# Four RWKV norm items between the output tiles, and halves taken out of PSUM by VectorE: a hybrid encoder layer on one Trainium2 core

## The chip, the cores and the metric

The kernel runs on 1 core of a Trainium2 chip. The metric is the device time of one execution in microseconds (us), the median of several runs. PE is TensorE (PEld its weight loads), DVE VectorE, ACT ScalarE, POOL GpSimd, SP SyncE, whose queue issues most DMAs.

## The reference

One encoder layer over 1536 tokens (1024 and 512), width 1024, all float32. An input projection feeds two mixers, RWKV-7 (8 heads of 64) and HGRN2 (4 heads of 128, a gated linear recurrence in chunks of 32), each in both directions of time. Then, per token:

```python
y_a = (((y - mean) * rsqrt(var + eps)) * lnx_w + lnx_b + bonus * v) * g      # RWKV, per head
y_b = o * rsqrt(mean(o * o) + eps) * gnorm_w * silu(gate)                    # HGRN, per head
x   = x + concat([y_a, y_b]) @ w_out
h2  = rms_norm(x, norm2_w)
x   = x + hier_moe(h2)        # router: 1 of 4 groups, 2 of 8 experts in it
out = rms_norm(x, final_norm_w)
```

## The kernel before

The program has several stages with a barrier of all engines between them. The change lies in one, `mix_hgrn_project_out`, from 1234 to 1699 us of the profiled execution. It runs four kinds of work on 12 tiles of 128 tokens:

- **The HGRN scan**, steps c = 0 to 11, each in both directions d. On PE: `scores` (64 small matmuls), `turn_k` (transposes of k), `out` (the step's output, in the PSUM bank `ps_o`), `grow` (the state's growth, in `ps_k`, which `turn_k` also uses). On DVE: `prep` (four scalings of the next keys and queries, L2279 to L2289), the mask on the scores (L2297), the state's update (L2306, four instructions) and, from c = 4 on, the add of the other direction (L2320).
- **12 RWKV items** k, tile `FINISHED[k]`: `r_sum` adds the two directions on GpSimd (L1930), `n_sq` squares on ACT (L2190), `n_ss` reduces and scales on DVE (L2326, L2329) with a root on ACT, `n_inv` inverts and multiplies on DVE (L2339, L2346), `n_wide` transposes on PE into the bank `ps_x` (L2121), from where ACT scales into `y` (four instructions, L2211), and `r_gate` adds the bonus and multiplies by the gate on DVE (L2351, L2353).
- **12 HGRN items**, the same steps for the other half of the heads: the square on ACT (L2194), the sum on PE into the bank `ps_y` (L2113), mean on DVE (L2333), root, inverse, a broadcast on ACT (L2204), the transpose into `ps_x` on PE, and on DVE the product out of `ps_x` and the gate (L2359, L2363).
- **12 output tiles** n: `half` multiplies by `w_out` in two halves of 512 columns (PSUM `ps_out`, two banks, one tile at a time), `x1` adds the residual on DVE (for n < 6 as two adds, L2369 and L2370), ACT squares x1 with a row sum (L2226), `msq` takes mean and root, `h2n` normalises on DVE (L2384, L2386), `turn` transposes h2 in two halves through `ps_x` to `h2T` (copied by ACT, L2235), `routed` multiplies by the router (L2157, into `ps_y`). For every second tile `choose`, `rank`, `weigh` and `place` sort tokens to experts.

For the first EARLY = 6 tiles the RWKV part of the product is made ahead: `r_half` on PE (L2130), `r_evict` copies each half to SBUF on ACT (L2217), into the tile's own place in `y` and a spare one, `r_add` adds the residual x there on GpSimd (L1935, L1936), and `x1` later adds this to the HGRN part. Each tile's x lies in one of three `work` buffers, loaded by `load_x` (L1984).

The order on every engine is written out once: `fillers()` makes a list of the small steps, each with a cost and a due time, and `schedule()` walks over the scan's steps and pours fillers into the gaps between them, up to a budget of 2.0 a gap for the first five steps and 6.0 after, a filler with due time t not before step t. All five engines walk the same list, each doing its own part, and each runs its part in order, waiting on semaphores. SP's part are the loads: `r_next` loads the next item's y, a slice of w_out or of x, and once the empty slots and the small router weights; `load_g` loads gates into two buffers used in turn.

Before, the list has all 12 RWKV items, one after the other, then HGRN item 0, and then, for n = 0 to 11, HGRN item n + 1 around output tile n. The waits that matter are in `r_half`, `x1`, `n_sq`, `n_ss` and `n_wide`; `Marks` and `Bank` count events (`at`, `ago`: after that event; `free`, `full`, `done`: states of a PSUM bank's use).

Of the kernel before, what the change touches and what calls it, by code (L numbers as in the profile page):

```python
# [15 lines left out]
ALU = mybir.AluOpType  # L16
# [3 lines left out]
P = 128  # L20
# [100 lines left out]
class Kernel:  # L121
# [1530 lines left out]
    def mix_hgrn_project_out(self):  # L1652
# [9 lines left out]
        UNITS = ITEMS + TILES  # L1662
# [3 lines left out]
        with ExitStack() as ctx:  # L1666
# [55 lines left out]
            act_r = Marks(self.sem("o_act_rwkv_half"), "half1 half0")  # L1722
            pool_x = Marks(self.sem("o_pool_residual"), "low high")
# [20 lines left out]
            is_r = lambda k: k < ITEMS  # L1744
# [28 lines left out]
            def fillers():  # L1773

                out = []
                for i in range(ITEMS + 5):
                    if 0 <= i - 6 < EARLY:
                        out.append(("r_evict", (i - 6, 0), 0, -1))
                    if 0 <= i - 7 < EARLY:
                        out.append(("r_add", (i - 7,), 0, -1))  # L1780
                    if 0 <= i - 8 < EARLY:
                        out.append(("r_load", (i - 8,), 0, -1))
                    if 0 <= i - 5 < EARLY:
                        out.append(("r_half", (i - 5, 1), 3.5, -1))
                    for name, k, cost in (("r_sum", i + 1, 0), ("n_inv", i - 2, 0), ("r_next", i, 1.0), ("n_sq", i, 0),
                                          ("n_ss", i - 1, 0.9), ("n_wide", i - 3, 1.1), ("r_gate", i - 4, 0)):
                        if 0 <= k < ITEMS:
                            out.append((name, (k,), cost, -1))
                    if 0 <= i - 5 < EARLY:
                        out.append(("r_evict", (i - 5, 1), 0, -1))  # L1790
                        out.append(("r_half", (i - 5, 0), 3.5, -1))
                ready = lambda n: max(FINISHED[n], mirror(FINISHED[n])) if n < TILES else 0

                def norm(name, n, cost=0.0):
                    if n < TILES:
                        out.append((name, (ITEMS + n,), cost, ready(n)))
# [103 lines left out]
            with nc.Block() as block:  # L1900
                @block.gpsimd
                def _(pool):
# [29 lines left out]
                    def r_add(n):  # L1932
                        x = work[n % RING_X]
                        self.waits(pool, act_r.at("half0", n), (x_loaded[n % RING_X], (n // RING_X + 1) * 16))
                        nc.gpsimd.tensor_tensor(rwkv(n), rwkv(n), by_k(x[:, 0:SPAN]), ALU.add).then_inc(*pool_x.inc("low"))  # L1935
                        nc.gpsimd.tensor_tensor(upper(n), upper(n), by_k(x[:, SPAN:]), ALU.add).then_inc(*pool_x.inc("high"))  # L1936
                    schedule(r_sum=r_sum, r_add=r_add, place=lambda g: self.scatter(pool, g))

                @block.sync
                def _(sp):  # L1940
# [20 lines left out]
                    def load_g(k):  # L1961
                        if k >= UNITS:
                            return
                        u = k % RING_G
                        if is_r(k):
                            self.waits(sp, dve_r.ago("gated", k, RING_G))
                            for dst, src_of in ((bv, self.bonusv), (gt, self.rgate)):
                                sp.dma_start(by_k(dst[u][:]), src_of[:, :, tile(FINISHED[k])].rearrange("j p t -> p j t")
                                             ).then_inc(g_loaded[u], 16)
                        else:  # L1970
                            t = FINISHED[k - ITEMS]
                            back = k - RING_G
                            self.waits(sp, dve_r.at("gated", back) if is_r(back) else dve_h.at("gated", back - ITEMS))
                            sp.dma_start(by_k(gt[u][:]), self.hgate[:, :, tile(t)].rearrange("j p t -> p j t")
                                         ).then_inc(g_loaded[u], 16)

                    def load_x(n):
                        if n < TILES:
# [3 lines left out]
                            elif n >= RING_X:  # L1982
                                self.waits(sp, pool_x.at("high", n - RING_X))
# [51 lines left out]
                    def r_next(k):  # L2035
# [824 lines left out]
```

## Time and profile before

| | |
|---|---|
| runs | 2422.94, 2429.05, 2430.99 us; median 2429.05 |
| profiled execution | 2425.25 us, span 2423.6 us |
| busy in the span | PE 2266.9 us (94%), DVE 1028.8, ACT 719.3, POOL 418.3 |
| the stage of the change | 1234 to 1699 us |

PE is the engine to read first: where it is idle, the column behind a row of the timeline says how long and for whom; the windows view gives the share of the full clock that it was granted (1.00 is 2.4 GHz, 0.50 is 1.2 GHz). A matmul's row has its pipelined duration, so costs are better taken from one row's start to the next one's. Each float32 matmul shows as two instructions, so a `half` is eight.

### The profile page before, as it was taken

The page shows a single profiled execution, that of the slowest core. Times are in us where ns is not written, and L with a number is a line of the kernel's source. Part 1 is how long each engine was busy: PE and PEld are TensorE (multiplying, and loading weights), DVE is VectorE, ACT ScalarE, POOL GpSimd, SP SyncE. Part 2 cuts the span into 40 slices and gives each one's busy share as a digit, 9 for nine tenths or more (in the row PEclk, how much of TensorE's full clock was granted, in tenths as well). Part 3 has the DMA queues.
Part 4 walks back from the last instruction along what each step waited for, and adds up shares of the span by engine and source line. Part 5 has one row for each costly group of instructions (what it writes and reads, how often), then busy time and mean ns, then how long its engine had stood idle before and what let it go on. Part 6 is the DMA issues. An engine that isn't in the chain of part 4 may idle for free. (4 is left out here: it accounts for less than half of the span.)

```text
span 2423.6 us, 64805 instructions
## 1 busy us (share of the span) xinstructions
PE 2266.9 (94%) x28110; PEld 1485.1 (61%) x28110; DVE 1028.8 (42%) x2175; ACT 719.3 (30%) x1446; POOL 418.3 (17%) x520
## 2 busy tenths in 40 slices
PE   7989999989999999999968888995899999999997
PEld 4444544445555555555556656753788888888883
DVE  3236777634745645645645645543111111111115
ACT  4224554534544534534512312221000000000003
POOL 1002222200000000000012100012433334333331
PEclk9999999999999999999969988997899999999999
DMA  4113343533342432432366733251899999999986
GB/s 137 35 49 130 133 153 122 190 71 90 90 125 65 117 99 69 121 95 68 109 193 179 214 111 102 92 184 48 325 360 358 332 360 332 357 331 357 363 308 227
DMA packets 359836, 436.48 MB, mean 180 GB/s; under 512 B 164896, under 2 KB 296112, under 8 KB 351408
## 3 DMA queue, kind: packets, MB, share of 16 engines
q1 hardware_dynamic: 343232, 397.94, 48.2%
q0 software_dynamic: 14256, 35.04, 5.9%
q8 instruction: 190, 3.11, 0.6%
q10 hardware_dynamic: 2112, 0.01, 0.1%
q14 instruction: 46, 0.38, 0.1%
HBM read 329.87 MB, written 102.93 MB: 179 GB/s over the span
## 5 line engine op out<-in xcount | busy, mean ns | idle before, releaser
L1161 PE MATMUL h_pp<-hT,r_wcol 128*128 128x512 f32 x832 | 414.1, 621 | 9.1 <-ACT h_iraw L1289 9.1
L2715 PE MATMUL e_ps_gu<-e_xT,e_wg 128*128 128x128 f32 x2048 | 236.6, 277 | 18.3 <-DVE e_xT L2790 18.3
L2715 PEld LDWEIGHTS e_ps_gu<-e_xT,e_wg 128*128 128x128 f32 x2048 | 233.8, 194 | 18.8 <-DVE e_xT L2790 18.8
L2715 PEld LDWEIGHTS e_ps_gu<-e_xT,e_wu 128*128 128x128 f32 x2048 | 233.7, 192 | 14.8 <-issue 14.8
L2715 PE MATMUL e_ps_gu<-e_xT,e_wu 128*128 128x128 f32 x2048 | 233.9, 275 | 0.0
L2724 PE MATMUL e_ps_y<-e_wd,e_hid 128*128 128x512 f32 x512 | 225.1, 593 | 1.1 <-DVE e_hid L2804 1.1
L1161 PEld LDWEIGHTS h_pp<-hT,r_wcol 128*128 128x128 f32 x832 | 142.1, 190 | 130.2 <-issue 109.2
L500 PE MATMUL h_pp<-hT,r_wcol 128*128 128x512 f32 x480 | 209.0, 593 | 1.3 <-DVE hT L770 1.3
L2797 DVE TENSOR_SCALAR e_y<-e_ps_y,e_row 128x512 f32<-128x512 f32 x32 | 24.0, 750 | 336.0 <-PE e_ps_y L2724 336.0
L2724 PEld LDWEIGHTS e_ps_y<-e_wd,e_hid 128*128 128x128 f32 x512 | 95.0, 191 | 108.3 <-issue 108.3
L500 PEld LDWEIGHTS h_pp<-hT,r_wcol 128*128 128x128 f32 x480 | 90.3, 190 | 109.7 <-issue 108.0
L2560 POOL DMA_INDIRECT e_x<-h,e_idx x140 | 136.4, 974 | 60.8 <-issue 30.8
L2763 ACT ACTIVATE e_silu<-e_ps_gu 128x512 f32<-128x512 f32 x32 | 19.1, 597 | 424.4 <-PE e_ps_gu L2715 424.3
L2141 PE MATMUL o_ps_out<-o_wout,y 128*128 128x512 f32 x288 | 140.1, 633 | 0.2 <-DVE y L2363 0.2
L1903 POOL MEMSET g_mask<- 128x256 f32 x1 | 0.3, 311 | 744.6 <-POOLq L1025 744.6
L1338 ACT ACTIVATE m_v<-m_ps_x 32x256 f32<-32x256 f32 x192 | 71.9, 374 | 145.1 <-PE m_ps_x L1220 143.4
L2804 DVE TENSOR_TENSOR e_hid<-e_ps_gu,e_silu 128x512 f32<-128x512 f32 x32 | 22.1, 692 | 211.1 <-PE e_ps_gu L2715 211.1
L752 POOL TENSOR_TENSOR r_spans<-r_spans 128x512 f32<-128x512 f32 x24 | 42.0, 1769 | 373.0 <-DVE r_spans L842 373.0
L500 PE MATMUL r_pp<-hT,r_wcol 128*128 128x512 f32 x240 | 105.4, 592 | 0.0
L2141 PEld LDWEIGHTS o_ps_out<-o_wout,y 128*128 128x128 f32 x288 | 56.3, 206 | 58.7 <-issue 58.7
L2759 ACT ACTIVATE e_y<-e_ps_y,e_row 128x512 f32<-128x512 f32 x32 | 22.0, 687 | 205.3 <-PE e_ps_y L2724 205.3
L500 PEld LDWEIGHTS r_pp<-hT,r_wcol 128*128 128x128 f32 x240 | 45.6, 190 | 56.9 <-issue 56.9
(374 smaller groups left out, 3456.8 us busy)
## 6 DMA issues: line engine op xcount, KB each, us to landing
e_wg<-in_moe_w_gate_dram SPq DMA_DIRECT2D x32, 2048.0 KB
e_wu<-in_moe_w_up_dram SPq DMA_DIRECT2D x32, 2048.0 KB, 14.6
e_wd<-in_moe_w_down_dram SPq DMA_DIRECT2D x32, 2048.0 KB
r_wcol<-in_w_in_dram SPq DMA_DIRECT2D x35, 512.0 KB, 5.3
ar<-r_ar SPq DMA_DIRECT2D x24, 512.0 KB, 2.7
kb<-r_kb SPq DMA_DIRECT2D x24, 512.0 KB, 2.8
m_ar<-ar SPq DMA_DIRECT2D x48, 256.0 KB, 4.7
m_kb<-kb SPq DMA_DIRECT2D x48, 256.0 KB, 3.5
```

Of the source, the lines that this page charges most:

```text
L500: last = nc.tensor.matmul(pp[k % SPANS][:], wcol[q][:, c], self.hT[:, c, s * SPAN:(s + 1) * SPAN], start=c == 0, stop=c == KT - 1)
L752: nc.gpsimd.tensor_tensor(gx[d][:], gi[d][:], sg[d][:], ALU.subtract).then_inc(*pool_aux.inc(f"gx{d}"))
L1161: last = nc.tensor.matmul(pp[n % 2][:], wcol[(k + 2) % 3][:, c], self.hT[:, c, span(s)], start=c == 0, stop=c == KT - 1)
L1338: last = nc.scalar.activation(out, ps_ru[quad[q]], ACT.Copy)
L2141: last = nc.tensor.matmul(ps_out[:, h * SPAN:(h + 1) * SPAN], y[:, k, tile(FINISHED[n])], wout[:, k, h * SPAN:(h + 1) * SPAN], start=k == ...
L2560: self.nc.gpsimd.indirect_dma_start(self.e_x[u][:, g], None, self.h2.rearrange("t (q e) -> (t q) e", q=4), bass.IndirectOffsetOnAxis(ap=se ...
L2715: last = nc.tensor.matmul(ps[:, q * P:(q + 1) * P], w[u][:, c, q * P:(q + 1) * P], xT[u][:, c * P:(c + 1) * P], start=c == 0, stop=c == KT ...
L2724: last = nc.tensor.matmul(ps_y[:, n * 512:(n + 1) * 512], hid[u][:, q * P:(q + 1) * P], wd[u][:, q, n * 512:(n + 1) * 512], start=q == 0, ...
L2759: return nc.scalar.activation(y[u][:, 0:512], ps_y[:, 0:512], ACT.Copy, scale=gate[u])
L2763: made = nc.scalar.activation(silu[:], ps_g, ACT.Silu)
L2797: return nc.vector.tensor_scalar(y[u][:, 512:], ps_y[:, 512:], gate[u], None, ALU.mult)
L2804: made = nc.vector.tensor_tensor(hid[u][:], ps_u, silu[:], ALU.mult)
```

## The change

Only RWKV items 0 to 7 (LEAD) stay ahead of the output tiles; items 8 to 11 take turns with HGRN items 1 to 4, in the list's loop over n. SEQ is the new sequence of norm items, which share buffers by their position p. `r_evict` becomes one DVE add of the PSUM half and x into SBUF; `r_add` on GpSimd is gone. `n_sq` of an HGRN item is queued one tile earlier. On SP, the second half of w_out, the slots and the router weights are issued at items 4 to 7, before at items 8 to 11.

```diff
+        LEAD = 8
+        SEQ = [("r", k) for k in range(LEAD)] + [("h", 0)]
+        for n in range(1, TILES):
+            SEQ += [("r", LEAD + n - 1)] * (LEAD + n - 1 < ITEMS) + [("h", n)]
+        UNITS = len(SEQ)
-            is_r = lambda k: k < ITEMS
+            is_r = lambda p: SEQ[p][0] == "r"
+            num = lambda p: SEQ[p][1]
+            def g_full(p):
+                return g_loaded[p % RING_G], sum(32 if is_r(q) else 16 for q in range(p % RING_G, p + 1, RING_G))
             def fillers():
...
-                for i in range(ITEMS + 5):
...
+                for i in range(LEAD + 5):
+                    early("r_evict", i - 6, 0, 0)
+                    early("r_load", i - 8, 0)
+                    early("r_half", i - 5, 3.5, 1)
+                    lead("r_sum", i + 1)
+                    lead("n_inv", i - 2)
+                    lead("r_next", i, 1.0)
+                    lead("n_sq", i)
+                    lead("n_ss", i - 1, 0.9)
+                    lead("n_wide", i - 3, 1.1)
+                    lead("r_gate", i - 4)
+                    early("r_evict", i - 5, 0, 1)
+                    early("r_half", i - 5, 3.5, 0)
+                for i in range(LEAD + 5, EARLY + 8):
+                    early("r_evict", i - 6, 0, 0)
+                    early("r_load", i - 8, 0)
                 norm("n_sq", 0)
                 norm("n_ss", 0, 0.9)
+                more("n_sq", LEAD)
                 norm("n_inv", 0)
+                more("n_ss", LEAD)
                 norm("n_wide", 0, 1.1)
+                norm("n_sq", 1)
                 for n in range(TILES + 1):
-                    norm("n_sq", n + 1)
+                    k = LEAD + n
+                    more("r_sum", k + 1)
+                    more("r_next", k)
+                    more("n_inv", k)
                     late("h2n", n - 1, 0)
                     if n >= EARLY:
                         late("half", n, 3.5, 0, 0)
                     norm("n_ss", n + 1, 0.9)
                     route("choose", n, 0)
                     late("turn", n - 1, 1.1, 0)
...
                     norm("n_inv", n + 1)
                     late("half", n, 3.5, 0, 1)
+                    more("n_wide", k, 1.1)
+                    more("n_sq", k + 1)
                     norm("n_wide", n + 1, 1.1)
+                    norm("n_sq", n + 2)
...
+                    more("r_gate", k)
                     late("turn", n - 1, 1.1, 1)
                     late("half", n, 3.5, 1, 1)
+                    more("n_ss", k + 1)
                     late("x1", n, 0)
                     late("routed", n - 1, 1.7)
...
-                    def r_add(n):
-                        x = work[n % RING_X]
-                        self.waits(pool, act_r.at("half0", n), (x_loaded[n % RING_X], (n // RING_X + 1) * 16))
...
                         load_y(k + RING_B)
                         if k < PAIRS:
                             load_wout(k)
-                        elif k < PAIRS + RING_X:
+                        if PAIRS <= k < PAIRS + RING_X:
                             load_x(k - PAIRS)
-                        elif k == KY:
+                        if PAIRS <= k < KY:
+                            load_wout(k)
+                        if k == KY - 2:
...
-                        elif k == KY + 1:
+                        if k == KY - 1:
...
-                        if k >= ITEMS - PAIRS:
-                            load_wout(k - ITEMS + KY)
...
-                        self.waits(eng, dve_r.at("gated", n), act_r.ago(f"half{h}", n, 1))
+                        self.waits(eng, dve_r.at("gated", n), dve_part.ago(f"half{h}", n, 1))
...
-                    def r_evict(n, h):
-                        self.waits(eng, pe_r.at(f"half{h}", n))
-                        nc.scalar.activation(upper(n) if h else rwkv(n), by_k(ps_out[:, h * SPAN:(h + 1) * SPAN]), ACT.Copy
-                                             ).then_inc(*act_r.inc(f"half{h}"))
...
+                        if k >= 2 and not is_r(k - 2):
+                            self.waits(eng, act_wide.at("wide", num(k - 2)))
...
+                    def r_evict(n, h):
+                        x = work[n % RING_X]
+                        self.waits(eng, pe_r.at(f"half{h}", n), (x_loaded[n % RING_X], (n // RING_X + 1) * 16))
+                        part = slice(h * SPAN, (h + 1) * SPAN)
+                        nc.vector.tensor_tensor(upper(n) if h else rwkv(n), by_k(ps_out[:, part]), by_k(x[:, part]), ALU.add
+                                                ).then_inc(*dve_part.inc(f"half{h}"))
...
-                            self.waits(eng, pe_out.at("out", n), pool_x.at("high", n))
+                            self.waits(eng, pe_out.at("out", n), dve_part.at("half0", n))
```

`early`, `lead` and `more` append a filler for items below EARLY, below LEAD and from LEAD on; `more` and `lead` carry no due time later than step 0, `norm` keeps the step in which the item's tile is finished.

## Rows read from the trace of the kernel before

**Rows 1.** Windows: stretch, its length, busy us of each engine, PEclk, DMA share, GB/s
```profile
1285.00:1375.00 90.00, 89.22 (x825) 64.52 (x823) 49.20 (x100) 25.81 (x60) 20.03 (x15) 1.00 0.65 194
1375.00:1520.00 145.00, 116.25 (x780) 83.10 (x779) 74.53 (x191) 37.60 (x80) 7.06 (x6) 0.85 0.39 120
1520.00:1660.00 140.00, 136.97 (x797) 89.59 (x796) 61.86 (x203) 34.21 (x63) 13.52 (x12) 1.00 0.35 122
```

**Rows 2.** Waits of PE, 1375 to 1400: us in total, times, longest
```profile
PE o_ps_x L2121 <- ACT y L2211: 7.2, 2, 5.3
PE o_ps_x L2121 <- ACT o_wide L2204: 5.3, 1, 5.3
PE o_ps_y L2113 <- ACT o_sq L2194: 2.1, 1, 2.1
```

**Rows 3.** Waits of PE, 1400 to 1545
```profile
PE o_ps_y L2113 <- ACT o_sq L2194: 10.0, 4, 3.9
PE o_ps_y L2113 <- DVE q_pos L1630: 2.0, 1, 2.0
PE o_ps_x L2150 <- DVE o_x L2386: 1.8, 2, 1.1
```

**Rows 4.** Timeline of PE: start, us, engine, line, operation
```profile
1398.82 1.12 PE L2121 MATMUL o_ps_x<-ident,o_wide 128*128 128x128 f32 x4 [5.34 <-ACT o_wide L2204]
...
1401.59 5.54 PE L2141 MATMUL o_ps_out<-o_wout,y 128*128 128x512 f32 x8 [0.16 <-DVE y L2363]
...
1427.21 0.26 PE L2073 MATMUL o_ps_s<-e_wg 128*32 128x32 f32 x6
...
1431.19 0.64 PE L2088 MATMUL o_ps_k<-ident,e_wd 128*128 128x128 f32 x4
...
1432.10 3.60 PE L2141 MATMUL o_ps_out<-o_wout,y 128*128 128x512 f32 x8
1435.53 1.87 PE L2157 MATMUL o_ps_y<-o_wr,o_h2T 128*128 128x36 f32 x16
...
1439.10 1.06 PE L2095 MATMUL o_ps_k<-e_wu,e_wg 128*128 128x128 f32 x8
```

**Rows 5.** Timeline of DVE, 1306 to 1310 and 1397 to 1414
```profile
1306.71 0.20 DVE L2339 RECIPROCAL o_var<-o_var 128x8 f32<-128x8 f32 x1
...
1307.61 0.68 DVE L2326 TENSOR_REDUCE o_var<-o_sq 128x8 f32<-128x512 f32 x1
...
1308.44 1.12 DVE L2306 SCALAR_TENSOR_TENSOR e_wg<-e_wg,g_upto,o_ps_k 128x128 f32<-128x128 f32 x4
1309.48 0.68 DVE L2351 TENSOR_TENSOR y<-y,o_bv 128x512 f32<-128x512 f32 x1
...
1397.50 0.15 DVE L2333 TENSOR_SCALAR o_var<-o_ps_y 128x4 f32<-128x4 f32 x1
...
1409.99 0.42 DVE L2279 TENSOR_TENSOR g_k<-e_wg,g_decay 128x256 f32<-128x256 f32 x1
...
1413.20 0.74 DVE L2359 SCALAR_TENSOR_TENSOR y<-y,o_gn,o_ps_x 128x512 f32<-128x512 f32 x1
```

**Rows 6.** Timeline of DVE and ACT behind output tile 2
```profile
1455.42 0.69 DVE L2369 TENSOR_TENSOR y<-o_ps_out,y 128x512 f32<-128x512 f32 x1
...
1456.75 1.06 ACT L2226 ACTIVATE o_x<-y 128x1024 f32<-128x1024 f32 x1 [4.16 <-DVE y L2370]
...
1459.75 1.28 DVE L2386 SCALAR_TENSOR_TENSOR o_x<-y,o_rq,o_n2w 128x1024 f32<-128x1024 f32 x1
```

**Rows 7.** Line L1984, the loads of x
```profile
DMA to landing us min/median/max: 3.6/5.2/7.1
```

**Rows 8.** Groups by line, 1300 to 1400: count, busy us, mean ns, idle us before
```profile
L2211 ACT ACTIVATE y<-o_ps_x,o_lnb,o_lnw 128x128 f32<-128x128 f32 x36 | 13.4, 452 | 4.0 <-PE o_ps_x L2121 4.0
```

**Rows 9.** Timelines of POOL and DVE near 1301
```profile
1301.40 1.45 POOL L1936 TENSOR_TENSOR y<-y,o_x 128x512 f32<-128x512 f32 x1
1301.65 1.75 DVE L2282 TENSOR_TENSOR e_wg<-e_wg,g_to 128x512 f32<-128x512 f32 x1
```

More of the change, by code:

```diff
@@ L1775, in fillers, with lead, early, more @@
                 out = []
-                for i in range(ITEMS + 5):
[L1777 to L1791, printed above, removed]
-                ready = lambda n: max(FINISHED[n], mirror(FINISHED[n])) if n < TILES else 0
+                at = {item: p for p, item in enumerate(SEQ)}
+                ready = lambda n: max(FINISHED[n], mirror(FINISHED[n])) if n < TILES else 0
+                def lead(name, k, cost=0.0):
+                    if 0 <= k < LEAD + (name == "r_sum"):
+                        out.append((name, (k,), cost, -1))
+                def early(name, n, cost, *more):
+                    if 0 <= n < EARLY:
+                        out.append((name, (n,) + more, cost, -1))
                 def norm(name, n, cost=0.0):
                     if n < TILES:
-                        out.append((name, (ITEMS + n,), cost, ready(n)))
+                        out.append((name, (at["h", n],), cost, ready(n)))
+                def more(name, k, cost=0.0):
+                    if LEAD <= k < ITEMS:
+                        out.append((name, (at["r", k] if name[0] == "n" or name == "r_gate" else k,), cost, 0))
                 def late(name, n, cost, *more):
@@ L1959, in load_y, with load_g @@
                         sp.dma_start(ob[u][:], rows[1]).then_inc(y_loaded[u], 16)
-                    def load_g(k):
-                        if k >= UNITS:
+                    def load_g(p):
+                        if p >= UNITS:
                             return
[L1964 to L1974, printed above, removed]
+                        u, back, t = p % RING_G, p - RING_G, FINISHED[num(p)]
+                        if back >= 0:
+                            self.waits(sp, (dve_r if is_r(back) else dve_h).at("gated", num(back)))
+                        for dst, src_of in ((bv, self.bonusv), (gt, self.rgate)) if is_r(p) else ((gt, self.hgate),):
+                            sp.dma_start(by_k(dst[u][:]), src_of[:, :, tile(t)].rearrange("j p t -> p j t")
                                          ).then_inc(g_loaded[u], 16)
@@ L1982, in load_x @@
                             elif n >= RING_X:
-                                self.waits(sp, pool_x.at("high", n - RING_X))
+                                self.waits(sp, dve_part.at("half0", n - RING_X))
                             sp.dma_start(work[u][:], src(FINISHED[n])).then_inc(x_loaded[u], 16)
@@ L2137, in half @@
                             if n == 0:
-                                self.waits(eng, (wout_loaded[1], 16 * PAIRS), act_r.at("half0", EARLY - 1))
+                                self.waits(eng, (wout_loaded[1], 16 * PAIRS), dve_part.at("half0", EARLY - 1))
                             self.waits(eng, dve_r.at("gated", n), dve_h.at("gated", n), dve_x.ago("x1", n, 1))
@@ L2186, in n_sq @@
                     def n_sq(k):
-                        self.waits(eng, dve_var.ago("sumsq", k, 2) if is_r(k - 2) else bank_y.full(("ss", k - 2)))
+                        if k >= 2:
+                            self.waits(eng, dve_var.at("sumsq", num(k - 2)) if is_r(k - 2) else bank_y.full(("ss", k - 2)))
                         if is_r(k):
-                            self.waits(eng, pool_sum.at("sum", k))
-                            nc.scalar.activation(by_k(sq[k % 2][:]), rwkv(k), ACT.Square).then_inc(*act_sq.inc("sq"))
+                            self.waits(eng, pool_sum.at("sum", num(k)))
+                            nc.scalar.activation(by_k(sq[k % 2][:]), rwkv(num(k)), ACT.Square).then_inc(*act_sq.inc("sq"))
                         else:
-                            t = FINISHED[k - ITEMS]
+                            t = FINISHED[num(k)]
                             self.waits(eng, summed(t))
@@ L2222, in x1 @@
                         if n < RING_X:
-                            self.waits(eng, pool_x.at("high", n + RING_X))
+                            self.waits(eng, dve_part.at("half0", n + RING_X))
                         elif n < EARLY:
@@ L2331, in n_ss @@
                         else:
-                            self.waits(eng, bank_y.full(("ss", k)), act_wide.ago("wide", k - ITEMS, 2))
+                            self.waits(eng, bank_y.full(("ss", k)))
                             nc.vector.tensor_scalar(r[:, 0:PAIRS], ps_y[:, 0:PAIRS], 1.0 / P, EPS_H, ALU.mult, ALU.add
@@ L2400, in place @@
                         self.place(eng, g, ps_y, bank_y.full(("rank", g)), (bank_y.read, 1), bank_y.done(("rank", g)))
-                    schedule(prep=prep, scores=scores, grow=grow, out=out, n_ss=n_ss, n_inv=n_inv,
+                    schedule(r_evict=r_evict, prep=prep, scores=scores, grow=grow, out=out, n_ss=n_ss, n_inv=n_inv,
                              n_wide=n_wide, r_gate=r_gate, x1=x1, msq=msq, h2n=h2n, routed=routed, choose=choose, place=place)
```

36 lines of the change are left out of this document (16 added, 20 removed).

## The prediction

> **What bounds the kernel now.** I read three views, coarse to fine. First the windows: of the stage that the diff touches, the stretch 1285 to 1375 us has PE busy 89.22 of 90 us at a granted clock of 1.00, 1520 to 1660 has 136.97 of 140 at 1.00, and 1375 to 1520 has 116.25 of 145 at 0.85 [rows 1]. So TensorE sets the pace, and what can be won or lost is 28.75 us of idle time and, since 1.2 instead of 2.4 GHz is granted in part of its busy time, about 116.25 x 0.15 = 17 us of slow matmuls, all in the middle stretch. Then the waits of PE. From 1375 to 1400 they sum to 14.6 us: the chain of the last norm items, through the single bank `ps_x` (ACT L2211), then HGRN item 0 [rows 2]. From 1400 to 1545 they sum to 13.8: for each of output tiles 0 to 4, PE has run out of other work while the chain x1, square, root, h2 runs on DVE and ACT (the square of the next HGRN item is queued on ACT behind x1's) [rows 3]. Last the timeline, for the order and length of what stands between.
>
> **Unit costs.** On PE [rows 4]: scores 1427.21 to 1431.19 = 4.0; k's transpose with the following one 0.9, so 0.45 each; a half 3.45; routed and out 3.6 together, taken as 1.7 and 1.85; grow 1.06 with its tail, so 0.95, and an HGRN sum of squares, as many instructions, the same. On DVE [rows 5]: an RWKV item's inverse and two products 0.9, its reduction and scaling 0.85, its gate two ops of 0.68, 1.35; prep 1409.99 to 1413.20 = 3.2; grow 1.1. The mask, a 128x1024 op with two operands, I take as 1.2 (h2's with three is 1.28). On the tile chain [rows 6]: x1 two adds, 1.3; ACT's square 1.06, with readout and hand-over 1.2; h2 1.28; between them the mean square 0.15 (as L2333), root 0.2 and inverse 0.2 (L2339), so 1.5 from the inverse to the end of h2.
>
> **The change, part by part.**
> *Eviction by DVE.* 12 ACT copies and 12 GpSimd adds go, 12 DVE adds come. DVE's add with a PSUM operand is 0.69 [rows 6], so 12 x 0.69 = 8.3 us of DVE. They lie at 1290 to 1375, where DVE is busy 49.2 of 90 us and PE 89.2 [rows 1]: cost 0, covered by PE. If that cover fails, up to 8.3. A gain: none, since ACT and GpSimd wait there, PE doesn't. The new wait for the x tile stands on DVE with grow and prep queued behind it; landing takes 3.6 to 7.1 us [rows 7], and in the new order x is asked for at least a half, a grow, an inverse with products and a gate (7 us) ahead of its add: 0. `x1` no longer waits for GpSimd, which had long been done: 0.
> *Loads moved on SP.* Four w_out loads, four of empty slots and five small weights go from items 8 to 11 to items 4 to 7, behind each item's own two y loads. PE is busy throughout: 0, bounded by one landing of 7.1. The gates of RWKV and HGRN items now alternate in the two buffers; each is asked for a whole tile ahead: 0. The other edited waits name the same events by new numbers, or events long past: 0.
> *A shorter lead.* With 8 items the list of early work ends in step c=5, and the last half0 (3.45) and one transpose move ahead of out(4,1). The gap shrinks to the start of HGRN item 0. Behind out(4,1) DVE does its add 0.65, prep(6) 3.2, an eviction 0.65, gate of item 7 1.35, grow 1.1 = 6.95, then item 0's scaling; from that scaling to PE's transpose took 1397.50 to 1398.82 = 1.3 [rows 4, 5], plus 0.35, as item 8's square now stands in between on ACT: 8.6. PE has grow and the sum of squares for 1.65 of it: it waits **6.95**, and later 1.3 on bank `ps_k`, as steps out(5,0) to grow(6,1) have no work between them. Before: 14.6.
> *Four items between the tiles.* I took the order of each engine from the diff's list with its budgets (2.0 up to c=4, then 6.0) and due times. Counted from the last half of tile n (us):
>
> | n | what DVE and ACT do up to the end of h2(n) | ends | PE's cover | PE waits | before |
> |---|---|---|---|---|---|
> | 0 | add, prep(7), grow, gate, reduction 7.2, begun a half and a grow ahead: 2.8; x1 1.3, square 1.2, mean .15, item 9's inverse .9, h2 1.5 | 7.9 | sum .95 | 6.95 | 4.6 |
> | 1 | PE's out and grow, then DVE's grow: 4.0; reduction .85, x1, square, mean, inverse, h2 5.05 | 9.9 | out, grow, routed, sum 5.4 | 4.5 | 2.0 |
> | 2 | mask after scores(8): 7.1; mean, inverse, h2 2.55 | 9.65 | routed, scores, k, sum 7.1 | 2.55 | 2.0 |
> | 3 | routed, k, out, its add: 4.8; prep(9) 3.2, mean, place 1.9, h2 1.5 | 11.55 | routed, k, out, rank, sum 5.45 | 6.1 | 3.2 |
> | 4 | mask after scores(9): 7.1; mean, root, h2 1.9 | 9.0 | 7.1 | 1.9 | 2.0 |
>
> (place 1.9 is an estimate, 11 small ops of 0.17, between L2333's 0.15 and L2339's 0.20 [rows 5]; rank .55 one from 4 of the instructions of which a sum has 8; in tile 3 the HGRN sum also waits for place, as now.) Sum 22.0, before 13.8: **8.2 lost**. The squares of the HGRN items are now ahead of x1 on ACT, so their sums no longer wait; but the turn behind them still waits for h2, so this alone wins nothing.
> *One bank.* An RWKV transpose is now followed on PE by an HGRN transpose into the same `ps_x`, and that by the tile's turn. ACT's four scalings take 4 x 0.452 = 1.8 in sum, 1.5 overlapped [rows 8], so PE waits 1.7 in each of tiles 0, 1 and 2; the turn then waits for DVE's product out of the bank, 1.0 in tile 1, 1.3 in tile 2 (behind prep(8)), 1.65 in tile 3: **9.05**, none of it there before.
>
> **The sum.** Idle after: 6.95 + 1.3 + 22.0 + 9.05 = 39.3; before 14.6 + 13.8 = 28.4: +10.9. Clock: before, nine waits (leaving out the two short ones of L2150) [rows 2, 3] stand against 17 us of slow work, 1.9 each; a half behind one takes 5.54, not 3.6 [rows 4]. After there are six long waits (the gap's and the table's five), and the four places of bank waits may or may not drop it: 11 to 19 us; I take eight, 15, since two of the places are close pairs: -2.2. Net **+8.7**. The profiled run took 2425.25 us (span 2423.6 and 1.65 around it), 3.8 below the median of the runs shown, 2429.05. On the profiled run the sum gives 2434; for the median I forecast **2438**. The case's own range, each table row 1 us off either way and the clock at its ends, is 2429 to 2449.
>
> *GpSimd beside DVE.* One L2282 took 1.75 us while GpSimd's add ran [rows 9], an op of its shape 0.68 [rows 5]. The sums of items 10 and 11 now run beside the tiles' DVE work; from the row each can hold DVE by up to 1.07, so 0 to 2.1, and I take 0, the two being short beside 40 us. [...]
>
> **The rivals.**
> *Faster.* The gap closes and the interleaving costs nothing: the tile waits stay at 13.8 and the bank waits vanish. Idle 8.25 + 13.8, 6.4 less; seven waits, 4 us less slow work: -10.4, about 2418. For it: DVE is busy only 74.5 of 145 us there [rows 1], so there is room. Against: it is order, not load; DVE meets prep or mask ahead of the mean square in tiles 0, 2, 3 and 4. It decides where x1's chain is done before PE's cover ends. Chance 0.16.
> *No change.* The tile waits are as summed but the bank waits are hidden, because PE reaches the transposes later than I think: idle +1.8, clock -6: -4, about 2425. Chance 0.17.
> *Slower still.* The first part bites: each `r_half` waits for DVE's eviction of the tile before, and DVE is more than one half (3.45) behind, which is the point from which it decides. All 8.3 us on top: about 2446. Against: PE waits for DVE once in that stretch, 0.78 of idle time in all [rows 1]. Chance 0.09.
>
> **How the numbers follow.** My forecast has 0.58: mostly slower, 0.42, the rest within. A measurement of this kernel can tell about 0.3%, 7.3 us, from no change. Slower by more: 0.42 + 0.08 = 0.50; faster by more: 0.13 of the first rival and 0.03 of the second = 0.16; within: 0.34. The range takes in the forecast's own, most of the faster rival and the third: 2419 to 2450; under it lies part of the faster case, over it two mishaps at once.
>
> **What would show it.** Right: PE's idle time between RWKV's last half and HGRN item 0's first half falls to about 8 us in one piece; PE's waits for h2 (now L2386) grow from 1.8 to some 20, and those for ACT's square vanish; waits of `ps_x` transposes for L2211 and L2359 appear in tiles 0 to 3, some 9 us; 1285 to 1375 stays as full as now. Wrong: if PE's turns don't wait longer than before, the table is wrong and it is faster; if `r_half` waits for DVE, the third rival holds.

## The result, and the profile after the change

The changed kernel takes **2448.69 us** (median of 6 runs, 2438.72 to 2450.97) against 2429.20 for the kernel before in the same series (6 runs, 2422.94 to 2435.18): ratio **1.0073**, 95% interval 1.0057 to 1.0089, so slower by some 18 us. The forecast was 2438, with 2450 as the upper end. The sign, the places of the waits and their sum came out as forecast; the cost was twice the forecast, and the missing half is TensorE's clock.

The profiled execution took 2450.47 us (span 2448.9). Its windows, cut at the same points of the work as [rows 1]: stretch, its length, busy us of PE, PEld, DVE, ACT and POOL, PEclk, DMA share, GB/s.

```profile
1289.00:1379.00 90.00, 87.98 (x726) 61.78 (x725) 47.27 (x95) 18.48 (x44) 4.23 (x3) 0.96 0.60 177
1379.00:1546.00 167.00, 128.66 (x905) 93.20 (x903) 81.69 (x212) 40.19 (x86) 6.90 (x6) 0.82 0.37 111
1546.00:1686.00 140.00, 136.98 (x767) 89.49 (x766) 60.49 (x199) 32.98 (x61) 13.09 (x12) 0.98 0.35 119
```

Two things are to be read from each row. Idle time is length less PE's busy time: 2.0, 38.3 and 3.0 us, 43.4 in all, against 0.8, 28.75 and 3.0, so 32.6, before [rows 1]. Slow work is PE's busy time multiplied by what the clock lacks to 1.00: 3.5, 23.2 and 2.7, so 29.4, against 17.4, all in the middle stretch, before. The first grew by 10.8 us, the second by 12.0: half of the loss is idle time and half is work that TensorE does at 1.2 instead of 2.4 GHz. Both are read from two single executions, which are 25.2 us apart; the medians are 19.5 us apart.

PE's waits in the middle stretch, up to 1400 us and then from 1400 to 1570 (us in total, times, longest), against [rows 2, 3]; of the two waits of L2109, one lies behind the stretch, at 1568:

```profile
PE o_ps_x L2142 <- ACT o_wide L2226: 5.7, 1, 5.7
PE o_ps_y L2134 <- ACT o_sq L2216: 1.8, 2, 1.2
...
PE o_ps_x L2171 <- DVE o_x L2412: 14.0, 5, 6.9
PE o_ps_x L2142 <- ACT y L2233: 5.1, 3, 1.7
PE o_ps_y L2134 <- DVE q_pos L1630: 4.8, 1, 4.8
PE o_ps_x L2171 <- DVE y L2378: 3.6, 3, 1.5
PE o_ps_k L2109 <- DVE e_wg L2323: 2.4, 2, 1.2
PE o_ps_y L2134 <- DVE logits L2417: 1.7, 1, 1.7
```

The gap before HGRN item 0 is now one wait of 5.7 us and one of 0.6 for its square. The turns (L2171) wait 14.0 us for h2, before 1.8, and the sums 1.8 for ACT's square, before 12.1. The two rows with ACT's scaling (L2233) and DVE's product (L2378) are the bank `ps_x`: 8.7 us, and nothing before.

Why a turn waits is seen behind tile 0's last half. The timelines of DVE and PE (start, us, engine, line, operation):

```profile
1414.44 0.42 DVE L2296 TENSOR_TENSOR g_k<-e_wg,g_decay 128x256 f32<-128x256 f32 x1
...
1417.65 1.12 DVE L2323 SCALAR_TENSOR_TENSOR e_wg<-e_wg,g_upto,o_ps_k 128x128 f32<-128x128 f32 x4
1418.68 0.69 DVE L2370 TENSOR_TENSOR y<-y,o_bv 128x512 f32<-128x512 f32 x1
...
1420.01 0.68 DVE L2345 TENSOR_REDUCE o_var<-o_sq 128x8 f32<-128x512 f32 x1
...
1420.80 0.69 DVE L2395 TENSOR_TENSOR y<-o_ps_out,y 128x512 f32<-128x512 f32 x1
...
1423.60 0.76 DVE L2365 TENSOR_TENSOR o_wide<-y,o_var 128x256 f32<-128x256 f32 x2
...
1424.47 1.28 DVE L2412 SCALAR_TENSOR_TENSOR o_x<-y,o_rq,o_n2w 128x1024 f32<-128x1024 f32 x1
...
1417.96 0.95 PE L2134 MATMUL o_ps_y<-allsum,o_sq 128*128 128x1 f32 x8
1425.81 1.11 PE L2171 MATMUL o_ps_x<-ident,o_x 128*128 128x128 f32 x4 [6.90 <-DVE o_x L2412]
1426.72 5.15 PE L2162 MATMUL o_ps_out<-o_wout,y 128*128 128x512 f32 x8
```

The half is done at 1417.96. DVE is still at work on prep(7), the state's update, item 8's gate (L2370) and item 9's reduction, so x1 (L2395) begins at 1420.80, and item 9's products (L2365) stand between it and h2. PE has one sum to do, waits 6.90 us, and the half after the wait takes 5.15 us instead of 3.60: the wait is paid a second time in the clock.

### The profile page after: what moved, and what is told of

Its sections match the earlier page's. It is cut to its first block and busy times, and to the rows that moved or that the text cites. A ratio compares the mean times of both kernels' runs of the same rounds, so it can differ in the third digit from the quotient of the medians.

```text
span 2448.9 us, 64799 instructions
## 1 busy us (share of the span) xinstructions
PE 2278.2 (93%) x28110; PEld 1491.2 (61%) x28110; DVE 1032.9 (42%) x2187; ACT 713.4 (29%) x1434; POOL 401.5 (16%) x508
## 5 line engine op out<-in xcount | busy, mean ns | idle before, releaser
L2741 PEld LDWEIGHTS e_ps_gu<-e_xT,e_wu 128*128 128x128 f32 x2048 | 233.7, 192 | 14.8 <-issue 14.8
L500 PEld LDWEIGHTS r_pp<-hT,r_wcol 128*128 128x128 f32 x240 | 45.6, 190 | 56.8 <-issue 56.8
```

What stands on the lines that cost most here:

```text
L500: last = nc.tensor.matmul(pp[k % SPANS][:], wcol[q][:, c], self.hT[:, c, s * SPAN:(s + 1) * SPAN], start=c == 0, stop=c == KT - 1)
L2741: last = nc.tensor.matmul(ps[:, q * P:(q + 1) * P], w[u][:, c, q * P:(q + 1) * P], xT[u][:, c * P:(c + 1) * P], start=c == 0, stop=c == KT ...
```

## The experiments

For each kernel that follows, one profiled execution is read between the stage's first scores matmul and the first expert matmul behind it. Idle is that length less PE's busy time; slow work is busy time times (1 less the granted clock), summed over windows of 1 us; "idle matmuls" are matmuls put in that compute nothing (their time is busy time less slow work less 349.3, which is what that leaves in the kernel before and in the changed one). Ratios are to the kernel before, with their 95% intervals.

| kernel | length | idle | idle matmuls | slow work | median us | ratio |
|---|---|---|---|---|---|---|
| before | 459.2 | 75.5 | | 34.4 | 2429 | 1 |
| changed | 481.4 | 86.7 | | 45.4 | 2448.7 | 1.0073 [1.0057, 1.0089] |
| lead12 | 461.4 | 78.6 | | 33.9 | 2431.9 | 1.0009 [0.9992, 1.0027] |
| act_evict | 482.2 | 87.5 | | 45.6 | 2441.4 | 1.0047 [1.0026, 1.0068] |
| filled | 464.2 | 68.5 | 15.2 | 31.2 | 2433.3 | 1.0007 [0.9991, 1.0022] |
| spread | 476.9 | 85.6 | | 42.2 | 2442.7 | 1.0052 [1.0036, 1.0067] |
| chain8 | 502.0 | 100.4 | | 51.8 | 2474.2 | 1.0182 [1.0154, 1.0210] |
| chain12 | 487.5 | 94.4 | | 43.4 | 2461.9 | 1.0141 [1.0114, 1.0167] |
| chain8b | 469.9 | 83.2 | | 37.4 | 2439.4 | 1.0041 [1.0023, 1.0058] |
| fill12 | 461.8 | 61.6 | 25.0 | 26.0 | 2429.1 | 1.0003 [0.9989, 1.0017] |
| fill12b | 454.2 | 55.6 | 25.3 | 24.0 | 2422.0 | 0.9976 [0.9958, 0.9994] |
| start | 456.6 | 79.5 | | 26.8 | 2428.2 | 0.9996 [0.9979, 1.0012] |
| best8 | 467.9 | 64.9 | 19.4 | 34.3 | 2427.6 | 0.9998 [0.9982, 1.0013] |
| best12 | 449.1 | 55.5 | 21.2 | 23.1 | 2418.4 | 0.9955 [0.9939, 0.9971] |

### Which part costs: lead12 and act_evict

**lead12** keeps all 12 RWKV items in front.

```diff
-        LEAD = 8
+        LEAD = ITEMS
-                    if 0 <= k < LEAD + (name == "r_sum"):
+                    if 0 <= k < min(ITEMS, LEAD + (name == "r_sum")):
```

> The changed kernel with all 12 RWKV items ahead of the first HGRN item again: what is left of the change is the eviction by VectorE, the loads moved on SP and the HGRN squares ahead of x1. Theory (the four interleaved items are the loss): the gap before HGRN item 0 is some 14 us again, the tile waits some 14, no waits on ps_x between the two kinds of items; 2428 to 2433 us, ratio to before 0.999 to 1.002. Rival A (the evictions on VectorE hold TensorE in the lead): 2436 to 2440, with r_half waiting for VectorE several times. Rival B (the first part alone wins and the interleaving loses more than its total): 2420 or less.

Measured: 1.0009, no difference that can be told from none; stage 461.4, 2.2 longer than before and 20 shorter than the changed one. Its middle stretch, 115.95 of 147 us at 0.85, reads almost as [rows 1]:

```profile
1379.00:1526.00 147.00, 115.95 (x801) 85.33 (x802) 73.33 (x187) 37.76 (x80) 4.38 (x4) 0.85 0.39 115
```

The theory holds, and rivals A and B fall: the interleaving is the loss. Two of lead12's waits in this stretch show what it adds:

```profile
PE o_ps_x L2171 <- DVE o_x L2412: 10.5, 5, 5.2
PE o_ps_y L2134 <- DVE q_pos L1630: 4.8, 1, 4.8
```

Without interleaving the turns wait 10.5 us for h2 already, as the HGRN squares are ahead of x1 here too. So the interleaving's share of the tile waits is 5.2 us (20.5 against 15.3), and not the whole growth of the waits for h2 from 1.8 to 14.0. The waits on `ps_x`, 8.7 us against 1.2 behind DVE's product, are the larger part of what it adds.

**act_evict** keeps the interleaving and gives the halves back to ACT and GpSimd.

```diff
-                        nc.vector.tensor_tensor(upper(n) if h else rwkv(n), by_k(ps_out[:, part]), by_k(x[:, part]), ALU.add
...
+                        nc.scalar.activation(upper(n) if h else rwkv(n), by_k(ps_out[:, h * SPAN:(h + 1) * SPAN]), ACT.Copy
...
+                    def r_add(n):
...
+                        nc.gpsimd.tensor_tensor(rwkv(n), rwkv(n), by_k(x[:, 0:SPAN]), ALU.add).then_inc(*pool_x.inc("low"))
+                        nc.gpsimd.tensor_tensor(upper(n), upper(n), by_k(x[:, SPAN:]), ALU.add).then_inc(*pool_x.inc("high"))
```

> The changed kernel with ScalarE and GpSimd taking the halves out again, the interleaving kept. Theory: the loss is in the interleaving, so 2445 to 2449, ratio to before 1.0065 to 1.0085, the 1.2 us wait of r_half for VectorE gone and the waits between the tiles as in the changed kernel. Rival A (evictions on VectorE): 2437 to 2441, ratio 1.003 to 1.005.

Measured: 1.0047, inside rival A's ratios, with an interval that reaches into the theory's and overlaps the changed kernel's (1.0057 to 1.0089). By time alone this is inconclusive: the evictions on DVE may cost nothing or some 6 us. The trace, of an execution that took 2447.7 us, 6 more than the median, has the stage at 482.2, as long as the changed one: the waits between the tiles are the same to 0.1 us, `r_half`'s wait of 1.2 for DVE is gone, and the gap's wait for ACT is 7.3 instead of 5.7. So in the traces the eviction by DVE costs one wait and saves about as much in the gap, and lead12, which has it too, shows no loss (its interval ends at 1.0027). Where the wait comes from, in the changed kernel's timelines:

```profile
1329.43 1.70 POOL L1962 TENSOR_TENSOR y<-y,o_ob 128x512 f32<-128x512 f32 x1 [11.15 <-DMA o_ob<-ytok]
...
1329.92 2.29 DVE L2302 TENSOR_TENSOR e_wd<-e_wg,g_to 128x1024 f32<-128x1024 f32 x1
...
1334.59 0.68 DVE L2388 TENSOR_TENSOR y<-o_ps_out,o_x 128x512 f32<-128x512 f32 x1
...
1335.42 2.81 PE L2151 MATMUL o_ps_out<-o_wout,y 128*128 128x512 f32 x6 [1.24 <-DVE y L2388]
```

A product of prep took 2.29 us while GpSimd added an item's two directions; the same instruction of prep(7), from 1415.38, took 1.22. Prep and the gate stand ahead of the eviction on DVE, and PE's next half waits for it. The Trainium skill (SBUF — State Buffer, Who interferes with whom) says that a VectorE instruction with two SBUF inputs contends with a GpSimd instruction that reads SBUF; the 1.07 us here agree. Whether one input in PSUM spares the evictions isn't shown: the 12 took 680 to 685 ns, but none of them ran beside a GpSimd add. The state's four updates (L2323), which read PSUM too, did so at 1269.44 and took 1.11 us, as elsewhere (1.12).

### Is it the clock: filled

**filled** is the changed kernel with matmuls that compute nothing in four of its waits.

```diff
+                    def fill(count):
+                        for i in range(count):
+                            nc.tensor.matmul(ps_x[:], self.ident[:], wout[:, 0, 0:SPAN], start=True, stop=True)
                     def n_wide(k):
+                        if SEQ[k] == ("h", 0):
+                            self.waits(eng, bank_x.free(("wide", k)))
+                            fill(6)
...
                     def turn(n, h):
+                        if h == 0 and n < 3:
+                            self.waits(eng, bank_x.free(("turn", n, h)))
+                            fill((7, 2, 2)[n])
```

> The changed kernel with matmuls that compute nothing put into four waits of TensorE (6 of 512 columns before HGRN item 0's transpose, 7, 2 and 2 before the first turns of tiles 0 to 2; about 5.2, 6.0, 1.7 and 1.7 us), written into ps_x ahead of the transposes that overwrite it. The waits themselves end no sooner, so what changes is the clock. Theory (the slow work of the middle stretch follows these waits): the granted clock stays at 1.00 behind them, slow work there falls by 7 to 10 us, and the time falls by as much: 2438 to 2442, ratio 1.004 to 1.0055. Rival (the clock falls for another reason, such as the small matmuls of the scan): no change, 2447 to 2450.

Measured: 1.0007, 16 us less than the changed kernel, more than was expected. Its windows, cut as above, and PE's timeline at the gap:

```profile
1289.00:1379.00 90.00, 87.37 (x744) 62.52 (x744) 51.67 (x100) 19.00 (x45) 4.07 (x3) 1.00 0.62 184
1379.00:1529.00 150.00, 129.87 (x906) 90.85 (x905) 75.36 (x197) 38.81 (x83) 6.91 (x6) 0.90 0.40 119
1529.00:1669.00 140.00, 136.57 (x783) 87.96 (x781) 63.50 (x210) 33.67 (x63) 13.07 (x12) 1.00 0.36 120
```

```profile
1379.65 3.60 PE L2140 MATMUL o_ps_x<-o_wout,ident 128*128 128x512 f32 x8
1383.72 0.66 PE L2149 MATMUL o_ps_x<-ident,o_wide 128*128 128x128 f32 x4 [0.48 <-ACT o_wide L2236]
```

The transposes that take 1.12 us behind a wait [rows 4] take 0.66 here, and slow work in the middle stretch falls from 23.2 to 13.0 us. Nothing that matters is computed sooner: idle time and idle matmuls together are 83.7 us, against 86.7. So the clock behind the waits is a cost of its own. The 10.2 us taken out of it here are more than the 5.8 that the change had added in this stretch: part of what filled gets back is slow work that the kernel before has too. So its time says what the clock costs in this order, not that the clock was most of what the interleaving lost. The other 6 us of slow work that this trace has less, 3.5 and 2.7 in the first and third row, lie where the code is the same as in the changed kernel; that they are owed to the filling isn't shown.

### Where the waits come from: spread, chain8, chain12, chain8b

**spread** puts RWKV's transposes ahead of the turn, apart from HGRN's.

```diff
+                    more("n_wide", k, 1.1)
                     late("turn", n - 1, 1.1, 0)
...
-                    more("n_wide", k, 1.1)
```

> The changed kernel with RWKV's transposes (n_wide) put ahead of the first turn of the tile before, where TensorE waits for h2 anyway, instead of right ahead of HGRN's transposes into the same bank ps_x. Theory (the bank waits cost their 5 us for ScalarE's scalings and some of the 3.6 for VectorE's product, and a little clock): 2440 to 2445, ratio 1.0045 to 1.0065. Rival (the waits only move to the turn, as h2 is late anyway): 2447 to 2450.

Measured: 1.0052. The time is in the range of the theory, but the trace says that the rival was right. PE's waits, 1375 to 1538:

```profile
PE o_ps_x L2142 <- DVE o_wide L2365: 7.0, 3, 5.5
PE o_ps_x L2171 <- ACT y L2233: 6.2, 3, 2.1
PE o_ps_x L2171 <- DVE y L2378: 5.9, 3, 3.4
...
PE o_ps_x L2171 <- DVE o_x L2412: 2.4, 2, 1.7
```

The wait for h2 has shrunk to 2.4, but the RWKV transposes now wait 7.0 for their products and the turn behind them 6.2 for ACT's scaling: the waits have moved, and idle time is 85.6 against 86.7. Its 3 us less of slow work are not the edit's: the first and third stretch, which it doesn't touch, have a clock of 1.00 here, 6.2 us less, while the middle one has 26.9 us, 3.7 more than the changed kernel:

```profile
1375.00:1538.00 163.00, 128.25 (x874) 94.15 (x875) 74.88 (x196) 38.66 (x83) 6.91 (x6) 0.79 0.37 109
```

A gain from the edit isn't shown.

**chain8** puts each tile's mean square and h2 right behind its x1 on DVE, and the next sum of squares ahead of rank and place; **chain12** is the same with LEAD = ITEMS.

```diff
+                norm("n_ss", 1, 0.9)
...
-                    late("h2n", n - 1, 0)
...
-                    norm("n_ss", n + 1, 0.9)
...
                     late("x1", n, 0)
+                    late("msq", n, 0)
+                    late("h2n", n, 0)
                     late("routed", n - 1, 1.7)
+                    norm("n_ss", n + 2, 0.9)
                     route("rank", n)
-                    late("msq", n, 0)
```

> The changed kernel with, behind each x1, the mean square and h2 of that tile at once on VectorE (ahead of the next RWKV item's inverse, of prep and of the mask), and the next sum of squares ahead of rank and place. The work is the same. Theory (it is the order on VectorE, other work ahead of the tile's mean square and h2, that makes TensorE wait for h2): the waits of the turns for h2 and of the sums for place, 18.8 us in the changed kernel, fall by 8 or more, slow work by some 3; 2434 to 2441, ratio 1.002 to 1.005. Rival (VectorE or ScalarE is simply full there, so that what is put off is waited for elsewhere): 2446 to 2452.

> The same order of the tile's chain with all 12 RWKV items ahead of HGRN item 0 (as in lead12). Theory: the tile waits of lead12 (5.2, 2.2, 1.9 for h2 and 4.8 for place) fall by some 6, 2422 to 2428, ratio 0.997 to 0.9995, so it stays some 10 us ahead of chain8 only by the waits between the two kinds of items and their clock. Rival: 2429 to 2434, as lead12.

Measured: 1.0182 and 1.0141, far slower, and both forecasts wrong. PE's waits in chain8, 1375 to 1700:

```profile
PE o_ps_y L2135 <- DVE logits L2418: 23.2, 7, 4.8
PE o_ps_x L2172 <- DVE o_x L2413: 6.4, 1, 6.4
```

The h2 part did what was meant: one wait of 6.4 is left of five. But the sum, put right behind `routed`, needs the bank `ps_y`, which DVE frees with the logits' add, and that add is now queued behind h2: 23.2 us that weren't there, seven times over, into the last tiles. Two edits in one kernel can't be told apart by its time; chain8b has one of them.

**chain8b** has the first edit alone, for tiles 0 to 4.

```diff
-                    late("h2n", n - 1, 0)
+                    if n > 5:
+                        late("h2n", n - 1, 0)
...
                     late("x1", n, 0)
+                    if n < 5:
+                        late("msq", n, 0)
+                        late("h2n", n, 0)
                     late("routed", n - 1, 1.7)
                     route("rank", n)
-                    late("msq", n, 0)
+                    if n >= 5:
+                        late("msq", n, 0)
```

> As chain8, but only the mean square and h2 of tiles 0 to 4 are moved up behind x1, and the sums of squares stay where the changed kernel has them. Theory (chain8 lost by its sums, which waited for the logits' add behind h2 on VectorE, and its order of the tile's chain was right): TensorE's waits for h2 fall from 14.0 us to some 7 (only tile 0's stays), slow work by 2; 2437 to 2443, ratio 1.003 to 1.006. Rival (putting h2 ahead on VectorE puts off what is waited for elsewhere): 2447 or more.

Measured: 1.0041, inside the theory's range, 8 us less than the changed kernel. PE's waits, 1375 to 1570:

```profile
PE o_ps_x L2176 <- DVE o_x L2417: 6.4, 1, 6.4
...
PE o_ps_y L2139 <- DVE logits L2422: 4.8, 1, 4.8
PE o_ps_y L2139 <- DVE q_pos L1630: 3.8, 1, 3.8
...
PE o_ps_y L1606 <- DVE logits L2422: 2.8, 1, 2.8
```

Waits for h2 fall from 14.0 to 6.4, but those for the logits grow from 1.7 to 7.6 (4.8 and 2.8), so idle falls only 3.5 and slow work 8.0, of which 2.7 lie in the third stretch (clock 1.00 here), where the order is the changed kernel's again. So the order on DVE is part of the loss, and something is taken back.

### Does the old order pay too: fill12, fill12b, start

**fill12** puts idle matmuls into the waits of lead12; **fill12b** moves two of the fills one item earlier.

```diff
                     def n_wide(k):
-                        if SEQ[k] in (("r", 10), ("r", 11)):
-                            fill((5, 2)[num(k) - 10], ps_y)
+                        if SEQ[k] in (("r", 9), ("r", 10)):
+                            fill((5, 2)[num(k) - 9], ps_y)
```

> The kernel of lead12 with matmuls that compute nothing in its eight longest waits of the middle stretch (5 and 2 of 512 columns before the transposes of RWKV items 10 and 11, 2 and 6 before HGRN item 0's sum of squares and transpose, 6, 2 and 2 before the first turns of tiles 0 to 2, 4 before HGRN item 5's sum of squares). Theory (slow work follows the waits in the old order too): slow work between 1388 and 1528, 15 us in lead12, falls by 8 to 12: 2420 to 2425, ratio 0.996 to 0.9985. Rival (the clock falls there for another reason): 2430 to 2434.

> As fill12, with the 5 and 2 idle matmuls before the transposes of RWKV items 9 and 10, where the waits of 4.4 and 1.9 us are, not of 10 and 11. Theory (fill12 got back 8 us of slow work and paid 8 us for matmuls that no wait covered): now the first stays and the second goes, 2421 to 2426, ratio 0.997 to 0.999. Rival (TensorE's clock pays nothing in the old order, as VectorE sets the pace there): 2429 to 2433.

Measured: fill12 1.0003, fill12b 0.9976, faster than the kernel before. In fill12 the wait of 4.44 us was still there, one item ahead of its fill: slow work fell by 7.9, and idle time with idle matmuls rose by 8.0 (86.6 against 78.6). With the fill where the wait is, the gain stays: fill12b is 7 us below fill12. By time fill12's forecast (2420 to 2425) missed and fill12b's (2421 to 2426) held; the traces of both show that the old order loses to the clock too.

**start** is the kernel before with 36 idle matmuls ahead of the stage's first scores.

```diff
+                    for i in range(36):
+                        nc.tensor.matmul(ps_x[:, 0:P], self.ident[:], self.ident[:], start=True, stop=True)
                     eng.wait_ge(cleared, 3)
```

> The kernel before with 36 matmuls of 128 columns that compute nothing at the start of the stage, where TensorE waits 15 us for VectorE's first products and then works at the lower clock for 26 us (13 us of slow work). Theory (the clock there is low because TensorE stood still): slow work in the first 40 us falls by 5 to 10, of which waits for VectorE and ScalarE take back some; 2420 to 2425, ratio 0.996 to 0.9985. Rival (that stretch is bound by VectorE and loads, so a faster TensorE waits instead): 2427 to 2431, ratio 0.999 to 1.001.

Measured: 0.9996, the rival. The first 40 us, of the kernel before and of start:

```profile
1244.00:1284.00 40.00, 30.47 (x274) 27.88 (x275) 23.16 (x43) 11.37 (x25) 9.80 (x7) 0.63 0.96 282
```

```profile
1250.00:1290.00 40.00, 27.67 (x291) 23.33 (x291) 22.25 (x43) 11.26 (x25) 10.01 (x7) 0.79 1.02 295
```

The clock rises from 0.63 to 0.79 and slow work falls from 11.3 to 5.8 us, but idle time rises from 9.5 to 12.3; the stage is 2.6 us shorter, which the time doesn't show. Here a faster TensorE waited longer for the others, and paid nothing that the time shows.

### Put together: best12 and best8

**best12** is lead12 with chain8b's order and fills for the waits that this leaves; **best8** is chain8b with fills in its four longest waits.

Two of best8's fills:

```diff
                     def n_ss(k):
+                        if SEQ[k] in (("h", 3), ("h", 5)):
+                            self.waits(eng, bank_x.free(("turn", num(k) - 2, 0)))
+                            fill(5 if num(k) == 3 else 4)
```

> All 12 RWKV items first, the order of chain8b for tiles 0 to 4, and idle matmuls in the waits that this leaves (5, 2, 2 and 6 in the gap, 6 before tile 0's turn, 3 before HGRN item 5's sum of squares). Theory: the gains of fill12b (some 6 us) and of the shorter waits (some 5) add up, 2416 to 2423, ratio 0.995 to 0.998. Rival (one takes the other's place): 2424 to 2430.

> The kernel of chain8b (four RWKV items between the tiles, h2 at once behind x1 for tiles 0 to 4) with idle matmuls in its four longest waits (6 before HGRN item 0's transpose, 7 before tile 0's turn, 5 and 4 before the sums of squares of HGRN items 3 and 5). Set beside best12 it says what the four interleaved items cost when order and clock are taken care of. Theory (the interleaving itself costs its waits on ps_x and their clock, some 10 us): slow work falls by some 10 us, 2427 to 2432, ratio 0.999 to 1.0015, 9 to 14 us behind best12. Rival (the clock was all that the interleaving cost): 2417 to 2423, as best12.

Measured: best12 0.9955, 2418.4 us, the fastest here, 10 us below the kernel before; best8 0.9998, 9 us behind it. Both times are as the theory had them. The middle stretch of best12, then of best8:

```profile
1378.00:1512.50 134.50, 128.01 (x867) 87.74 (x867) 74.94 (x192) 38.98 (x83) 4.09 (x4) 0.96 0.42 127
```

```profile
1379.00:1532.50 153.50, 138.05 (x932) 93.77 (x930) 79.35 (x208) 39.70 (x85) 6.63 (x6) 0.89 0.39 117
```

best12 is idle for 6.5 us there, best8 for 15.5, of which its trace puts 5.1 on ACT's scalings and 3.5 on the product out of `ps_x`, as in the changed kernel. So the interleaving costs some 9 us by the medians, with order and fills as they are here. These 8.6 us on the bank are the largest part that the trace names; no run gives the transposes a second bank, so what the bank alone is worth isn't shown. One number missed: best8's slow work, expected to fall by some 10, is 34.3 in the profiled execution, against 37.4 in chain8b; that execution took 2436.97 us, the longest of its 12.

## Why the prediction was right or wrong

- **Eviction by DVE**, forecast 0: nearly right by the traces, not settled by act_evict's time. 12 adds of 0.68 us lie beside PE's work; one `r_half` waits 1.24, and the gap gets 1.6 back (act_evict). GpSimd's two late sums, which might have held DVE, began at 1403.34 and 1430.04, when DVE was idle; the hold of 1.07 came earlier, in that one `r_half` wait. The rival "slower still" is this mechanism, once instead of twelve times, and lead12 shows no loss that a measurement can tell.
- **Loads moved on SP**, 0: no wait for any of them appears in the changed kernel, and lead12 has them too.
- **A shorter lead**, forecast 6.95 and 1.3: 6.35 (0.6 and 5.7) and 1.2. A further 1.2 us, HGRN item 1's sum behind ACT's square, was not in it.
- **Four items between the tiles**, forecast 22.0: 20.5 (14.0 for h2, 4.8 for place, 1.7 for the logits). Tile by tile it is 6.90, 4.15, 2.42, 5.12 and 1.87 against 6.95, 4.5, 2.55, 6.1 and 1.9, so the sum is no chance; tile 0's turn began 7.85 us behind the half, forecast 7.9. That waits for the square would go and come back as waits for h2 held: 12.1 to 1.8.
- **One bank**, forecast 9.05: 8.7, in the tiles that were named. spread shows that it isn't saved by moving the transposes to where the turn waits.
- **The sum's idle part**, forecast 39.3 and +10.9: 38.3 in the middle stretch, +10.8 over the three stretches.
- **The sum's clock part, -2.2, is the step that failed.** I counted long waits, nine before and eight after, at 1.9 us each, and took 15 us of slow work where there were 17. Measured are 29.4, so +12.0, a miss of 14. 8 us of it lie in the middle stretch, where the price per wait was the wrong measure. The windows of the gap, up to the end of tile 0's first half, before and after, show it:

```profile
1375.00:1407.00 32.00, 17.19 (x81) 13.15 (x81) 17.17 (x35) 10.51 (x27) 2.69 (x2) 0.68 0.48 140
```

```profile
1379.00:1404.60 25.60, 18.05 (x138) 14.12 (x137) 11.80 (x24) 4.03 (x9) 1.26 (x1) 0.60 0.40 114
```

Idle time fell from 14.8 to 7.6 us there, in fewer waits, and slow work rose from 5.5 to 7.2. Short waits were paid for too: behind two of 1.74 and 0.93 us in tile 1, a half took 4.82 us instead of 3.60. Over the whole middle stretch slow work is 17.4 for 28.75 idle us before and 23.2 for 38.3 after, 0.61 us for each idle us in both, and 0.56 in lead12 (17.4 for 31.05). By that rate, 10.8 us more idle time would have been put down at +6 or 7, not -2. It is no constant either: spread has 26.9 for 34.75, 0.77. filled shows that the price is real and separate. The other 6 us, 3.5 in the lead and 2.7 behind 1546, stood nowhere in the forecast, which had those stretches at 1.00 [rows 1].
- **The other rivals.** "Faster" needed tile waits of 13.8 and no bank waits, and "no change" hidden bank waits; neither is in the trace. The range held the result only by its upper end, and with slow work of 29.4 us where the prediction's own bounds were 11 to 19, that it did is partly luck.

What stays open is what made the clock fall in the lead and behind 1546 in some traces and not in others, and how much of the median these falls carry.

## What to carry to other kernels

Where TensorE sets the pace, price a wait at its length and again at the slow work that follows it, and take that rate from the kernel's own windows as slow us per idle us, not from a count of waits; it is a first estimate, as it ran from 0.56 to 0.77 in the unfilled kernels read here. Where a wait can't be removed, matmuls that compute nothing, put right there and no longer than it, get the second price back (fill12b, best12); two fills one item off gave back what all eight had gained (fill12). Work that is poured between the steps of a chain makes it late where it stands ahead of that chain on the engine which ends it, or shares a PSUM bank with it. But putting the chain first has a price where it puts off what TensorE needs sooner (chain8, 23.2 us).

## What the runs showed of the hardware

The clock fell with no idle time in the 11 us ahead of it: PE's last wait had ended at 1285.68. The changed kernel's windows around one step's scores, and its PE timeline:

```profile
1292.00:1296.00 4.00, 4.00 (x97) 3.75 (x97) 2.96 (x9) 0.57 (x3) 1.27 (x1) 1.00 0.43 175
1296.00:1300.00 4.00, 4.00 (x15) 2.56 (x15) 3.08 (x4) 1.63 (x4) 0.00 (x0) 0.59 0.45 130
```

```profile
1294.87 1.97 PE L2102 MATMUL o_ps_s<-e_wg,e_wd 128*128 128x32 f32 x16
1296.68 1.08 PE L2109 MATMUL o_ps_k<-ident,e_wd 128*128 128x128 f32 x4
```

The same step in spread, whose order is the same up to there, by windows and by timeline:

```profile
1292.00:1296.00 4.00, 4.00 (x15) 2.09 (x15) 3.12 (x4) 0.78 (x2) 1.20 (x1) 1.00 0.55 154
```

```profile
1290.22 1.97 PE L2102 MATMUL o_ps_s<-e_wg,e_wd 128*128 128x32 f32 x16
1292.03 0.63 PE L2109 MATMUL o_ps_k<-ident,e_wd 128*128 128x128 f32 x4
```

PE is busy for all of both stretches. Behind the scores, many small matmuls of 32 columns, the transposes took 1.08 us in one execution and 0.63 in the other. The changed kernel has two more such falls, to 0.62 in 1364 to 1368 and in 1562 to 1566, each behind a step's scores; the kernel before and lead12 have none between 1300 and 1370. So a full row of PE doesn't say that the clock is up, PEclk has to be read beside it, and the same instructions can meet either level: in the first and third stretch together the changed kernel's trace has 6.2 us of slow work, spread's and filled's none, about as much as one of the smaller edits here is worth. No kernel was profiled twice, so how often a fall comes isn't shown.
